# Planned sample tokens beside the last state-space half, with the state stores on ScalarE's queue

## The edit

The sample steps enter the planner as two plans of their own, with ranks that place them from the second half of the last state-space unit (13) on. Their first steps wait for the end of unit 13's dense work (`DEND`) and not for the end of its recurrence. The state updates have a PSUM ring of their own, of the two banks that the dense ring leaves, and the delta net's outputs the third; small tiles of the head chain are doubled. Loads of states stay on SyncE, with a step for each; stores are issued by ScalarE (`sts`, `hns`). Tiles are laid out anew so that both kinds fit beside unit 13: of the state-space buffers one of three is outside its region and can be loaded early, and the second BZ is gone. The `p4` semaphore is gone: w_out and the delta net's mixed rows are loaded once the delta-net part is stored, the other rows in two pieces, and x for the residual is loaded ahead through three buffers instead of four.

```diff
+DEND = [(P, ('z', 13, k, 2, 0)) for k in (0, 1)] + [(P, ('fs', 13, j)) for j in (0, 1)]
+DFREE = [(V, ('zc', 13, k, q)) for k in (0, 1) for q in range(3)] + [(A, ('ft', 13, j)) for j in (0, 1)]
+
+
+def plan_sample_gdn(p):
+    r = period(13, 1) + 30
+    p.add(S, ('sin',), 0.6, r, DEND + [(S, ('spill', 7), 2.0)])
+    for h in range(8):
+        w = [(S, ('stl', h - 1), 5.0)] if h else [(S, ('sin',))]
+        if h >= 3:
+            w.append((A, ('sts', h - 3), 6.0))
+        p.add(S, ('stl', h), 0.1, r, w)
+    for g in (0, 1):
+        p.add(P, ('skt', g), 0.45, r, [(S, ('sin',), 5.0), (A, ('gend',))], 'R', (A, ('skt', g)))
+        p.add(A, ('sktq', g), 2.0, r, [(P, ('skt', g))])
...
+    for h in range(8):
+        g = h // 4
+        for i in range(4):
+            w = [(P, ('sks', h, i - 1))] if i else [(S, ('stl', h), 6.0), (V, ('sqk', g))] + ([(P, ('so', h - 2))] if h >= 2 else [])
+            p.add(P, ('sks', h, i), 0.9, r, w, None if i else 'R', (A, ('kqt', h)))
+        p.add(A, ('kqt', h), 0.35, r, [(P, ('sks', h, 3))])
+        w = [(A, ('kqt', h)), (A, ('svt', g))] + ([(P, ('sx', h - 2))] if h >= 2 else [(P, ('y', 12, 15))])
+        p.add(P, ('sktok', h), 0.15, r, w, 'R', (V, ('srh', h)))
+        p.add(V, ('srh', h), 0.36, r, [(P, ('sktok', h))])
+        w = [(V, ('srh', h)), (S, ('spb',), 3.5), (A, ('skd',))]
+        if h >= 2:
+            w += [(L, ('sxz', h - 2)), (P, ('so', h - 2))]
+        p.add(P, ('sx', h), 0.25, r, w, 'R', (A, ('sxk', h)))
+        p.add(A, ('sxk', h), 0.65, r, [(P, ('sx', h))])
+        w = [(A, ('sxk', h)), (V, ('sqk', g))]
+        if h == 0:
+            w += DFREE
+        elif h == 4:
+            w += [(V, ('sf5', 0))]
+        p.add(P, ('so', h), 0.5, r, w)
+        p.add(L, ('sxz', h), 3.6, r, [(A, ('sxk', h))] + ([(P, ('su', h - 1, 3))] if h else [(P, ('y', 12, 15))]))
+        for s4 in range(4):
+            w = [(L, ('sxz', h)), (A, ('skt', 1)), (P, ('sks', h, 3))]
+            if h == 0 and s4 < 2:
+                w += DFREE
+            p.add(P, ('su', h, s4), 0.9, r, w, 'U', (V, ('su', h, s4)))
+            p.add(V, ('su', h, s4), 1.4, r, [(P, ('su', h, s4))])
+        p.add(A, ('sts', h), 0.1, r, [(V, ('su', h, 3))])
...
+    w = [(V, ('sf5', 1)), (A, ('sts', 7), 6.0), (A, ('sts', 6), 6.0), (A, ('sts', 5), 6.0)]
+    for q in range(4):
+        p.add(L, ('wo', q), 1.2, r + 50, w if q == 0 else [(L, ('wo', q - 1))])
+    p.add(S, ('mixg',), 0.2, r + 50, [(S, ('smix', 1), 2.5), (P, ('su', 7, 3)), (P, ('str', 1))])
...
+def plan_sample_ssm(p):
+    r = period(13, 1) + 60
+    p.add(S, ('sbcl',), 0.1, r, DEND + [(S, ('spill', 13), 2.0)])
+    p.add(S, ('x2',), 0.2, r + 50, [(S, ('spill', 13), 3.0), (S, ('ft', 13, 0), 3.0), (S, ('ft', 13, 1), 3.0), (V, ('fs', 13, 1))])
+    send = [(V, ('ym', 13, 15)), (S, ('ym', 13, 15), 2.0), (S, ('hend', 13), 2.0)]
+    p.add(S, ('ssl',), 0.4, r, send + [(S, ('spill', 13), 2.0)])
+    p.add(S, ('mixs',), 0.2, r + 50, send + [(P, ('y', 12, 15)), (P, ('y', 13, 15))])
+    for b in range(8):
+        w = [(S, ('hnl', b - 1), 5.0)] if b else DEND
+        if b == 1:
+            w.append((S, ('ssl',)))
+        elif b == 2:
+            w += [(P, ('sxt', 1)), (P, ('alp',))]
+        elif b >= 3:
+            w.append((A, ('hns', b - 3), 6.0))
+        p.add(S, ('hnl', b), 0.1, r, w)
...
+    for b in range(8):
+        g = b // 4
+        for s4 in range(4):
+            k = 4 * b + s4
+            w = [(S, ('hnl', b), 6.0)] if s4 == 0 else [(P, ('sht', b, s4 - 1))]
+            if k >= 2:
+                w.append((P, ('syo', (k - 2) // 4, (k - 2) % 4)))
+            elif k == 1:
+                w.append((S, ('ssl',), 4.5))
+            p.add(P, ('sht', b, s4), 0.45, r, w, 'R', (A, ('sht', b, s4)))
+            p.add(A, ('sht', b, s4), 0.6, r, [(P, ('sht', b, s4))])
+            w = [(A, ('sht', b, s4))]
+            if s4 == 0:
+                w.append((A, ('syo', b - 2)) if b >= 2 else (V, ('y', 13, 14 + b)))
+            p.add(P, ('syo', b, s4), 0.9, r, w)
+            w = [(L, ('bz', g)), (V, ('sxt', g)), (A, ('alp',)), (P, ('sht', b, s4))]
+            if b == 0 and s4 < 2:
+                w += DFREE
+            p.add(P, ('shu', b, s4), 0.9, r, w, 'U', (V, ('shu', b, s4)))
+            p.add(V, ('shu', b, s4), 1.4, r, [(P, ('shu', b, s4))])
+        p.add(A, ('syo', b), 0.3, r, [(P, ('syo', b, 3)), (S, ('ssl',))])
+        p.add(A, ('hns', b), 0.1, r, [(V, ('shu', b, 3))])
...
 def make_order():
-    p = Plan({'D': 3, 'R': 3})
+    p = Plan({'D': 3, 'R': 3, 'U': 2})
     plan_start(p)
     plan_weights(p)
     for u in range(NU):
         plan_dense(p, u)
         (plan_gdn if UNITS[u][0] == 'g' else plan_ssm)(p, u)
+    plan_sample_gdn(p)
+    plan_sample_ssm(p)
     out = p.lists()
-    tail = [('gs', 0)]
-    for h in range(8):
-        tail += [('gsh', h)]
-        if h % 4 == 3:
-            tail += [('gsf', h // 4)]
-    tail += [('ss', 0)]
-    for b in range(8):
-        tail += [('ssb', b)]
-    for g in (0, 1):
-        tail += [('ssy', g)]
-    for e in (P, A, V, S):
-        out[e] += tail
     return out, p
...
+    PSU = Ring([PB_[0][:, :], PB_[2][:, :]])
+    GOB = PB_[1][:, :]
...
+    SRH, SXB, SXK = ([M.take("%s%d" % (n, i), 128) for i in (0, 1)] for n in ("srh", "sxb", "sxk"))
...
+    HN = [M.take("hn0", 2048)]
+    HTS = [M.take("hts0", 512)]
...
+    BZ = M.take("bz", 2048)
+    X1_EARLY = (M.at - MX_AT) // 8192
+    hn2_at = M.at
+    SX = M.take("sx", 1024)
+    SAE = M.take("sae", 1024)
+    HN += [M.take("hn1", 2048), Region(hn2_at, 8192).take("hn2", 2048)]
+    HTS += [M.take("hts1", 512)]
...
+        dense_last = [None] * 3
         for name, *arg in ORDER['pe']:
+            if name in ('so', 'su', 'shu') and PSU.n == 0 and PSU.held[0] is None:
+
+                dense_last = PSD.held
+                PSU.held = [dense_last[0], dense_last[2]]
             steps[name](*arg)
 
 
-        pe.wait_ge(*C.at('mixt'))
+        PS8.held = [PSU.held[0], ('ssm', 1), PSU.held[1], *PSR.held, ('syo', 6), ('syo', 7)]
+        pe.wait_ge(*C.at('mixt_g'))
+        pe.wait_ge(*C.at('mixt_p'))
...
+        def sts(h):
+            for s4 in range(4):
+                act.wait_ge(*C.at('su', h, s4))
+            act.dma_start(gst_s[:, h].rearrange("s k v -> k s v"), v3(ST[h % 3], 16)).then_inc(
+                C.inc('gst_s%d' % (h % 3), 'gst_s', h, by=16), 16)
+
+        def hns(b):
+            for s4 in range(4):
+                act.wait_ge(*C.at('shu', b, s4))
+            act.dma_start(sst_s[:, 2 * b:2 * b + 2].rearrange("s h p n -> (h p) s n"), v3(HN[b % 3], 16)).then_inc(
+                C.inc('sst_s%d' % (b % 3), 'sst_s', b, by=16), 16)
...
-        pool.wait_ge(*C.at('p4'))
-        for q4 in range(4):
+            if g == 1:
+                pool.wait_ge(*C.at('ps', 'shu', 3, 3))
+            done(pool.tensor_tensor(v3(BZ, 16), tl(SBT, g).unsqueeze(1).to_broadcast([128, 16, 128]), rm, ALU.mult), 'bz', g)
+
+        def wo(q4):
+            if q4 == 0:
+
+                pool.wait_ge(*C.at('sfin', 1))
+                for h in (5, 6, 7):
+                    pool.wait_ge(*C.at('gst_s', h))
             pool.dma_start(WO3[:, :, q4 * 512:(q4 + 1) * 512], w_out_v[:, :, q4 * 512:(q4 + 1) * 512]).then_inc(
                 C.inc('wo%d' % q4, 'wo', q4, by=16), 16)
...
+        def stl(h):
+            if h >= 3:
+                sp.wait_ge(*C.at('gst_s', h - 3))
             dma(v3(ST[h % 3], 16), st_g[:, h].rearrange("s k v -> k s v"), 'st%d' % (h % 3), 'st_in', h)
...
-        def gsh(h):
-            for s4 in range(4):
-                sp.wait_ge(*C.at('su', h, s4))
-            dma(gst_s[:, h].rearrange("s k v -> k s v"), v3(ST[h % 3], 16), 'gst_s%d' % (h % 3), 'gst_s', h)
-            if h >= 1 and h + 2 < 8:
-                sp.wait_ge(*C.at('gst_s', h - 1))
-                load_st(h + 2)
...
-            for h in (5, 6, 7):
-                sp.wait_ge(*C.at('gst_s', h))
-            sp.wait_ge(*C.at('str', 1))
-            sp.wait_ge(*C.at('sfin', 1))
-            for b in range(3):
-                load_hn(b)
...
+        def mixg():
+            sp.wait_ge(*C.at('smix_g', 1))
+            sp.wait_ge(*C.at('ps', 'su', 7, 3))
+            sp.wait_ge(*C.at('ps', 'str', 1))
+            dma(MIXT3[:, 0:8, :], MIXd[0:8].rearrange("k p t -> p k t"), 'mixt_g', 'mixt_g')
...
-        for ev in (('sst_s', 5), ('sst_s', 6), ('sst_s', 7), ('smix_s', 1), ('smix_g', 1), ('cst_out', 34), ('cst_out', 35),
-                   ('ps', 'sym', 1), ('sym', 1)):
-            sp.wait_ge(*C.at(*ev))
-        sp.sem_inc(C.inc('p4', 'p4'), 1)
-        for q in range(4):
-            dma(MIXT3[:, 4 * q:4 * q + 4, :], MIXd[4 * q:4 * q + 4].rearrange("k p t -> p k t"), 'mixt',
-                *(('mixt',) if q == 3 else ('mixt_', q)))
-        for dq in range(4):
-            for ot in range(9):
-                i = 9 * dq + ot
-                if i >= 4:
-                    sp.wait_ge(*C.at('out', (i - 4) % 9, (i - 4) // 9))
```

(111 more changed lines are left out.)

492 lines of the change are left out of this document (308 added, 184 removed).

## The program it belongs to

```python
def gated_delta_chunked(q, k, v, g, beta, S0):
    ...
    def step(S, inp):
        u_i, w_i, qk_i, qd_i, kd_i, gl_i = inp
        v_new = u_i - jnp.einsum('bhcd,bhde->bhce', w_i, S)
        o = jnp.einsum('bhcd,bhde->bhce', qd_i, S) + jnp.einsum('bhij,bhje->bhie', qk_i, v_new)
        S = S * gl_i[..., None, None] + jnp.einsum('bhcd,bhce->bhde', kd_i, v_new)
        return S, o
    ...

def ssd_chunked(x, dt, A, Bh, Ch, h0):
    ...
    def step(h, inp):
        cd, st, al = inp
        y_off = jnp.einsum('bhis,bhps->bhip', cd, h)
        return h * al[..., None, None] + st, y_off
    ...

def hybrid_layer(x, gdn_conv, gdn_S, ssm_conv, ssm_h, p):
    ...
    o, gdn_S_new = gated_delta_chunked(q, k, v, g, beta, gdn_S.astype(jnp.float32))
    ...
    y, ssm_h_new = ssd_chunked(xs, dt, A, Bh, Ch, ssm_h.astype(jnp.float32))
    ...
    mix = jnp.concatenate([o, y], axis=-1)
    x = x + mix @ p['w_out'].astype(jnp.float32)
    h2 = rmsnorm(x, p['ffn_norm_w'])
    ff = jax.nn.silu(h2 @ p['w_gate'].astype(jnp.float32)) * (h2 @ p['w_up'].astype(jnp.float32))
    return x + ff @ p['w_down'].astype(jnp.float32), ...
```

## Baseline

| | before |
|---|---|
| median of 3 timed runs | 3239.42 us (3235.28 to 3241.68) |
| the profiled execution | 3238.94 us, span of its slowest core (core 2) 3237.4 us |
| spans of the 8 cores | 3200.4 to 3237.4 us |
| PE busy | 2741.5 us (85%) |
| DVE busy | 1554.8 us (48%) |
| ACT busy | 873.7 us (27%) |
| POOL busy | 228.1 us (7%) |
| DMA | 250.40 MB, mean 77 GB/s |

### Profiler output for the unedited kernel

The page is one execution under the profiler, slowest core; times in us unless marked ns, Lnnn a source line. Parts: engine busy times, 40 slices in busy tenths (PEclk is TensorE's granted clock), DMA queues, the critical chain, the costliest instruction groups (busy, mean ns, idle before and its releaser), DMA issues.

```text
span 3237.4 us, 56650 instructions; the slowest of 8 cores (3200.4 to 3237.4 us)
## 1 busy us (share of the span) xinstructions
PE 2741.5 (85%) x18700; PEld 1850.5 (57%) x18700; DVE 1554.8 (48%) x3450; ACT 873.7 (27%) x2278; POOL 228.1 (7%) x217
## 2 busy tenths in 40 slices
PE   3779989889898878888557684979999999999995
PEld 2667777677787757767444451444444444444442
DVE  4665766666666647658532331243222333322235
ACT  5634444444444433344210110110000000000003
POOL 2000000000000000000011100010110001011000
PEclk9889999999999979989766676979999999999998
DMA  9433334334334335444143459347775555677542
GB/s 223 97 70 56 59 65 64 59 52 69 55 65 66 53 32 48 52 56 53 34 117 108 122 142 186 93 69 79 79 79 61 51 58 67 78 78 79 61 45 117
DMA packets 516406, 250.40 MB, mean 77 GB/s; under 512 B 363641, under 2 KB 487445, under 8 KB 512410
## 3 DMA queue, kind: packets, MB, share of 16 engines
q0 software_dynamic: 307152, 105.00, 30.5%
q1 hardware_dynamic: 208974, 141.78, 17.9%
HBM read 302.02 MB, written 49.71 MB: 109 GB/s over the span
## 4 chain that ended last, share of the span: by engine, by line
PE 73%; DVE 10%; DMA 6%; issue 5%; ACT 2%; POOL 1%; SPq 1%; DVEq 1%; ACTq 0%; POOLq 0%
PE pb L1043 11%; PE pb L1411 11%; PE pb L1415 11%; PE pb L1423 11%; PE pb L1003 7%; PE pb L1388 4%; PE pb L1077 4%; PE pb L997 2%; DVE tmb L1896 2%; PE pb L1312 1%; PE pb L1187 1%; DMA wo<-w_out 1%; PE pb L1353 1%; PE pb L1346 1%; PE pb L1194 1%
## 5 line engine op out<-in xcount | busy, mean ns | idle before, releaser
L1043 PE MATMUL pb<-hT,w 128*128 128x348 bf16 (+1 forms) x2976 | 502.8, 320 | 31.4 <-ACT hT L1469 13.3
L1043 PEld LDWEIGHTS pb<-hT,w 128*128 128x128 bf16 x2976 | 296.7, 100 | 178.3 <-issue 35.4
L1896 DVE TENSOR_TENSOR fft<-sil,pb 128x512 bf16<-128x512 f32 x132 | 73.2, 554 | 609.6 <-PE pb L1415 609.6
L1411 PE MATMUL pb<-h2t,wg 128*128 128x512 bf16 (+1 forms) x2112 | 364.7, 326 | 1.3 <-DVE h2t L1896 1.3
L1415 PE MATMUL pb<-h2t,wu 128*128 128x512 bf16 (+1 forms) x2112 | 364.7, 326 | 0.0
L1423 PE MATMUL pb<-wd,fft 128*128 128x512 bf16 x1584 | 343.6, 379 | 7.1 <-DVE fft L1896 7.1
L1875 ACT ACTIVATE sil<-pb 128x512 f32<-128x512 f32 x132 | 64.8, 491 | 935.2 <-PE pb L1411 935.2
L1896 DVE TENSOR_TENSOR x<-x,pb 128x512 f32<-128x512 f32 x396 | 271.6, 687 | 84.2 <-PE pb L1423 83.7
L1411 PEld LDWEIGHTS pb<-h2t,wg 128*128 128x128 bf16 x2112 | 179.4, 98 | 169.9 <-issue 1.5
L1415 PEld LDWEIGHTS pb<-h2t,wu 128*128 128x128 bf16 x2112 | 179.0, 98 | 166.1
L1423 PEld LDWEIGHTS pb<-wd,fft 128*128 128x128 bf16 x1584 | 154.3, 98 | 193.0 <-issue 8.7
(11 more groups left out here) (372 smaller groups left out, 3890.6 us busy)
## 6 DMA issues: line engine op xcount, KB each, us to landing
w<-w_in POOLq DMA_DIRECT2D x52, 512.0 KB, 7.1
wd<-w_down POOLq DMA_DIRECT2D x11, 2048.0 KB, 22.2
wg<-w_gate POOLq DMA_DIRECT2D x44, 512.0 KB, 7.6
wu<-w_up POOLq DMA_DIRECT2D x44, 512.0 KB, 10.5
xs<-xin SPq DMA_DIRECT2D x17, 1024.0 KB, 7.3
xs<-xin SPq DMA_DIRECT2D x36, 256.0 KB, 3.2
y<-wd SPq DMA_DIRECT2D x9, 1024.0 KB, 3.9
gbc<-GRd SPq DMA_DIRECT2D x32, 256.0 KB, 3.4
```

The costliest lines, as they stand in the source:

```text
L1043: ins = pe.matmul(b[:, 0:n + 4], W3[:, kc, :], hT3[:, kc, t0:t0 + n + 4], start=(kc == 0), stop=(kc == 15))
L1411: ins = pe.matmul(b[:, 0:n], wg[:, kc, :], H2T3[:, kc, t0:t0 + n], start=(kc == 0), stop=(kc == 15))
L1896: done(dve.tensor_tensor(out, a, b, op), *what)
```

## Measured

Faster: a run takes 3.9% less time than it did.

| | before | after |
|---|---|---|
| ratio of the times, 95% interval | 1 | 0.9613 (0.9593 to 0.9633) |
| the profiled execution | 3238.94 us, span 3237.4 us | 3127.03 us, span 3125.2 us (core 7) |
| PE busy | 2741.5 us (85%) | 2735.2 us (88%) |
| first w_out product, mean of 8 cores | 1973 us | 1852 us |
| the same, slowest core | 1989 us | 1877 us |

The kernel got faster by 3.9%, about 125 us. All of it lies ahead of the output projection; what follows takes the same time.

What follows compares the result with a forecast made beforehand. The dependency chain bounded the stretch before, TensorE's 264 us after. At nine tenths that is 293 us; with 12 us added the projection begins near 1850 instead of 1989: 3239 - 139 = 3100 us, range 3070 to 3150.

Steps and rivals of the forecast that it cites:

- TensorE's work as the floor: Dense projections' end to output projection: once stages overlap, TensorE's own 264 us limits the stretch; long groups keep their cost.
- Filled to nine tenths: Same stretch: with TensorE filled to nine tenths it takes about 293 us and ends near 1838 us.
- w_out hidden behind the samples, 36 us: Before the output projection: the bare 36.4 us of w_out load vanish, as it starts about 1720 and lands by 1850.
- The last half filled: Last state-space half: TensorE, busy 39.6 of its 68 us, gets filled by sample stages running beside it.
- The queue of the stores: State stores: the change moves them off the queue that also issues the loads; no separate size given.
- stalls of the half: Last state-space half and every head: load waits stall them, overlap gains nothing, about 3255 us; chance of slower 0.03.

## Looking back

### Why the prediction was right, and where its steps failed

The forecast was 3100 us (3070 to 3150), 139 us less. Measured was a ratio of 0.9613 (0.9593 to 0.9633), about 125 us less; the times were 3110 to 3127 us. The direction, the range and the place were right; three steps on the way were wrong, one more held only in part, and it is luck that their errors nearly cancel.

**The cause.** TensorE stands idle for much less time between the end of the dense projections and the first w_out product: 173 us before and 67 after, mean of the 8 cores (180 and 75 us on the slowest). That is 107 of the 121 us by which the projection starts earlier. The other 14 us are busy time, at a granted clock of 0.73 instead of 0.66. Two parts of the change did it, the overlap of the two sample parts and the planned order inside them.

The runs price the parts step by step, from the kernel before (ratio 1) to the changed one:

- No stage beside another, w_out last, the old head-by-head order, but the new queue for the stores, the doubled small tiles and the loads ahead: 0.9958 (0.9925 to 0.9992), 14 us less.
- The planned order inside the stages: 0.9763 (0.9724 to 0.9802), 63 us less. This run has the stores on SyncE; the one time with them on ScalarE gives 0.977.
- w_out loaded beside the state-space samples: 0.9832 (0.9782 to 0.9883), 22 us more.
- The two sample parts beside each other: 0.9577 (0.9530 to 0.9624), 83 us less.
- Both beside the last half, which is the changed kernel: 0.9613, 12 us more.

The steps of 63 and 83 us are clear of the intervals, those of 22 and 12 us are not. The prices hold in this order only. With the samples begun beside the last half, laying the two sample parts beside each other is worth 39 us (0.9733 to 0.9613) and not 83. The old order with the overlaps kept was not run, so what the order is worth there stays open.

The planned order acts in two ways. In the delta-net samples, products of the next head run while a head's chain waits for GpSimd's spread of the keys and for the round trip of the inverse through DRAM: 50 us of TensorE's waits became 25 on one core, and the stage took 167 us instead of 185. The state-space samples took 123 us instead of 157, but not by less idle time (36 and 32 us on the same core); the same products took 93 us of busy time instead of 121, at a granted clock of 0.80 instead of 0.69. Why the clock was higher is not shown.

**TensorE's work as the floor: right in kind.** The step said that the stretch is limited by TensorE's 264 us once the stages overlap, and that the long groups of products keep their cost. The work held, 1168 products before and after. Their cost did not: a 128x512 product of the state updates took 772 ns instead of 924 in the delta net, and 758 ns instead of 890 in the state-space part (slowest cores). The mean start of the projection over the cores was 1852 us; the prediction said 1850, but counted from the slowest core, and there it was 1877.

**Filled to nine tenths: wrong.** The stretch on the slowest core took 332 us at 257 busy, 77%, not 293 us at 90%. A large part of the difference is DMA traffic: TensorE waited 33.1 us for state-space states, where a store took 15.6 us beside w_out instead of 6.1. With three quarters of the stores' bytes left out the kernel took 0.9505 (0.9449 to 0.9561), about 35 us less than the changed one; about half of that came off TensorE's idle time and half off its busy time, at a granted clock of 0.78 instead of 0.73. The prediction counted 203 us of full DMA share against 293 and took it as fitting below; shares that add up over the whole stretch say nothing of its last 71 us, where the mean share of the engines was 1.11 (the columns: stretch and us; busy us and instructions of TensorE, its weight loads, VectorE, ScalarE and GpSimd; granted clock, DMA share, GB/s):

```profile
1806.00:1877.00 71.00, 41.75 (x193) 30.45 (x193) 19.67 (x62) 9.45 (x21) 4.37 (x4) 0.69 1.11 195
```

**w_out hidden behind the samples, 36 us: wrong.** The load was to start at about 1720 us and to land for free. It started at 1806 on the slowest core, when only the state-space tail was left, and what it saved it took from the state streams. With the load held back until everything is stored the kernel took 3093 and 3111 us, no more than the changed one (0.958): the samples ended 29 us earlier, with stores of 5.9 us instead of 15.6, and the wait for w_out was 19 us. So the 36 us of before were not all left to hide. The mixed rows, loaded beside w_out then, are for the most part loaded ahead now; that this makes the difference is likely, but was not tried alone.

**The last half filled: wrong.** The 28 us that TensorE idled beside that half were counted as room. With the samples held back until the half's end the kernel took 0.9577 (0.9530 to 0.9624), no slower than with the overlap. With the samples' steps between its own the half ended 38 us later, and the inputs of the state-space samples, which are loaded into its region, came 25 us later. Only where the two sample parts follow one another did the overlap with the half pay, about 32 us (0.9832 to 0.9733): it fills what the other overlap otherwise fills. The prediction named stalls of the half as its risk, but not that they cancel the benefit.

**The queue of the stores: it was named among what the change does, and no gain of it shows.** With the stores back on SyncE the kernel took 0.9616 (0.9553 to 0.9678), against 0.9613. The Trainium skill, "DMA: Bandwidth & Descriptors", section "Issuing engines are not separate DMA queues", says that DMAs begun by several engines run on the same 16 DMA engines, so that several issuers save only time on the issuing sequencers. The two ratios agree with that.

In short, the sum came near because errors cancelled: the order inside the stages, which the prediction did not price by itself, brought 63 us where no stages overlap, while the last half and w_out, undone one at a time, gave nothing back.

### What to carry to other kernels

When a change overlaps several stages and also reorders inside them, price the two apart: put all stages one after the other with the new order before crediting the overlap. Two overlaps can fill the same idle time, so undo them together as well as one at a time. For a load that is moved early, look at what else is on the DMA engines in exactly those microseconds; a wait of 19 us is not worth hiding where it slows a stream that the path hangs on by 29. And an overlap with a stage that the next one needs finished pays only if that stage does not end later by as much.

### What the hardware showed that was not expected

TensorE ran at the lower of its two levels in stretches that it filled by the busy count. Windows of 15 us of the profile after, core 7 (columns as above):

```profile
1695.00:1710.00 15.00, 15.00 (x48) 10.76 (x48) 5.46 (x17) 0.64 (x2) 0.00 (x0) 0.50 0.38 106
1710.00:1725.00 15.00, 15.00 (x66) 12.64 (x66) 4.21 (x14) 3.41 (x14) 3.61 (x1) 0.59 0.40 114
...
1740.00:1755.00 15.00, 15.00 (x77) 10.28 (x76) 8.06 (x30) 2.93 (x7) 3.61 (x1) 0.91 0.67 192
1755.00:1770.00 15.00, 15.00 (x92) 11.23 (x92) 8.30 (x31) 3.21 (x16) 3.61 (x1) 1.00 0.71 204
```

The same kind of product shows what this costs: the 128x512 state updates of the delta net in the first of these windows, and in the last.

```profile
L1485 PE MATMUL pb<-sxz,skt 128*128 128x512 f32 x6 | 5.8, 1108 | 0.0
```
```profile
L1485 PE MATMUL pb<-sxz,skt 128*128 128x512 f32 x7 | 3.9, 627 | 0.0
```

At a granted clock of 0.50 (1.2 GHz) one took 1108 ns, at 1.00 (2.4 GHz) 627 ns. Just before, TensorE had been idle for about half of the time (7.63 of 15 us and 8.10 of 15 us busy in the two windows from 1665 on), waiting for a store of 17.6 us and the load behind it. If the waits are what brought the clock down, a wait for states costs more than its own length; no run tests that by itself. What is shown is that a busy time is not a fixed amount of work: in the state-space samples the same products took 121 us of TensorE in one order and 93 us in another. The Trainium skill, "TensorE: Matmul & The Clock Gate", section "What's actually happening", says that "the default state is throttled, and activity releases the throttle"; the climb from 0.50 to 1.00 over these windows agrees, while the first of them shows full busy time at half clock.
